# A decoder layer on eight cores: x loaded first, weights a pair ahead, squares dealt out, more staging

## The diff under test

1. Start: x of chunk 0 is issued ahead of the constants on SP; slot 1's weights on POOL wait for the last piece of x (before: for nothing), and so does all that stands behind them on POOL, chunk 1 of x and the next slots among it.
2. First tile: the squares of chunk 1 stand behind the second j of the first pair, no longer behind the fourth.
3. The memory norm's sums and apply, the scaling of pool_mix (pms) and the first K block become one step behind (1, 0); all later blocks move up by one half pair, and the last half pair of p1 stands behind the fold.
4. 19 staging buffers instead of 13. Two of the new ones lie over squares, four over the normed memory mhT.
5. In the up projection, where there is no `between`, the weights are issued one pair earlier in the order of POOL. In ffn1 of tiles 0 to 2 the next tile's sixteen squares are dealt out, one behind each j from the second pair on (`drip`), and its two norms' rest runs at (0, 1) and (0, 4) of p2. They have a third tot buffer, for which the arena grows by 1 KB.
6. `tail_hook` runs ones, stat and apply one group earlier. Its chains are 7 and 4 long instead of 8 and 5, so each has one ones-product more. In the scores the second chunk's apply comes four and four.

```diff
-NMST = 13
+NMST = 19
...
-    ARENA = 102 * 1024
+    ARENA = 103 * 1024
...
-    tot2 = [ov(f"tot{i}", 94 + i, [128, SUB], BF16) for i in range(2)]
+    tot3 = [ov(f"tot{i}", (94, 95, 102)[i], [128, SUB], BF16) for i in range(3)]
...
-    mst = [ov(f"mst{i}", 50 + i if i < 5 else 85 + i, [128, 512], BF16) for i in range(NMST)]
+    mst = [ov(f"mst{i}", 50 + i if i < 5 else 85 + i if i < 15 else 31 + i, [128, 512], BF16) for i in range(NMST)]
...
+    load_chunk(0, 1)
     S.dma("sp", [(small[:], small_d)], [], [const_b], "dma:const")
...
             (n0, n1)[s].sq(gi - 1)
-            if s == 1 and gi == 2:
+            if s == 1 and gi == 1:
                 n0.ones()
                 n0.stat()
-            if s == 1 and 4 <= gi <= 7:
-                n0.apply(2 * gi - 8, 2 * gi - 6)
+            if s == 1 and 3 <= gi <= 6:
+                n0.apply(2 * gi - 6, 2 * gi - 4)
...
+        ahead = 0 if between else 1
+        got = {}
         for pi, pair in enumerate(pairs):
-            loaded = [wload(w13_d[l][jp], key=("ffn", l, jp)) for jp in pair]
+            for jp in [jp for p in pairs[:pi + 1 + ahead] for jp in p]:
+                if jp not in got:
+                    got[jp] = wload(w13_d[l][jp], key=("ffn", l, jp))
...
+                        if pi == 0 and s == 0 and between and j == 1:
+                            deferred.pop(0)()
                         if s == 0 and j == (3 if between else 0):
                             run_deferred()
+                        if pi >= 1 and drip:
+                            drip.pop(0)()
...
+    def mem_rest():
+        mnorm.rest()
         S.op("dve", lambda e: e.tensor_tensor(
             out=pms[:], in0=pmf[:], in1=small[:, O_PSCALE:O_PSCALE + 4].unsqueeze(2).to_broadcast([128, 4, 128]),
             op=ALU.mult), CB + pmf_b, pms_b)
+
+    def pool_fold():
         st, sbuf = wload(wupb_d)
...
-        nx1 = xnorm(O_G_XA, 1, bank=4, chain=5)
+        nx1 = xnorm(O_G_XA, 1, bank=4, chain=4)
...
-                   ev_o, hook=tail_hook(xnorm(O_G_XA, 0), nx1))
+                   ev_o, hook=tail_hook(xnorm(O_G_XA, 0, chain=7), nx1))
...
-            if i < 3:
-                n1.apply((0, 3, 6)[i], (3, 6, 8)[i])
+            if i < 2:
+                n1.apply(4 * i, 4 * i + 4)
...
-    wpre(("ffn", 0, 1), w13_d[0][1])
+    wpre(("ffn", 0, 1), w13_d[0][1], [xin[0][1][7]])
...
-            mb = [mnorm.sq_all, mnorm.rest] + mem_blocks()
+            mb = mem_blocks()
+            mb = [mnorm.sq_all, lambda f=mb[0]: (mem_rest(), f())] + mb[1:]
...
-            na, nb_ = first_norm(0), first_norm(1)
-            hooks[(0, 1)].append(na.sq_all)
-            hooks[(0, 4)] += [na.rest, nb_.sq_all]
-            hooks[(0, 7)].append(nb_.rest)
+            na, nb_ = first_norm(0), first_norm(1, tk=2)
+            drip = [lambda n=n, kc=kc: n.sq(kc) for n in (na, nb_) for kc in range(8)]
+            hooks[(0, 1)].append(na.rest)
+            hooks[(0, 4)].append(nb_.rest)
```

More of the change, by code:

```diff
@@ L346, in v3, with load_chunk @@
         return st[:, 0:a * b].rearrange("p (a b) -> p a b", a=a)
+    def load_chunk(k, step=4, after=(), queue="sp"):
+        xt, xb = xin[k % 2]
+        for lo in range(0, 8, step):
+            S.dma(queue, [(xt[:, lo:lo + step, :], x_d[k, :, lo:lo + step, :])], after, xb[lo:lo + step], f"dma:x{queue}{k % 2}_{lo}")
+    load_chunk(0, 1)
     S.dma("sp", [(small[:], small_d)], [], [const_b], "dma:const")
@@ L625, in mem_blocks @@
         return out
-    def load_chunk(k, step=4, after=(), queue="sp"):
-        xt, xb = xin[k % 2]
-        for lo in range(0, 8, step):
-            S.dma(queue, [(xt[:, lo:lo + step, :], x_d[k, :, lo:lo + step, :])], after, xb[lo:lo + step], f"dma:x{queue}{k % 2}_{lo}")
     def first_norm(c, **kw):
@@ L983, in xattn, with scores_mm @@
         vos = [pre_issued.pop(("vo", half)) for half in range(2)]
-        def scores_mm(i):
+        def scores_mm(i, hps=(0, 1)):
             tk = slice(i * 128, (i + 1) * 128)
-            for hp in range(2):
+            for hp in hps:
                 bk, bb = psum_at((i % 3) * 2 + hp)
```

19 lines of the change are left out of this document (10 added, 9 removed).

## The program it belongs to

```python
x = x + 0.5 * swiglu(rmsnorm(x), ffn1)          # 1024 -> 2816 -> 1024: (silu(h w1) * (h w3)) w2
x = x + mixer(rmsnorm(x))                        # gated linear attention | causal pooling, gated merge
x = x + cross_attention(rmsnorm(x), rmsnorm(mem))  # 4 heads, 256 memory tokens
x = x + 0.5 * swiglu(rmsnorm(x), ffn2)
return rmsnorm(x)
```

## Where the time went without the edit

| | us |
|---|---|
| median of 3 runs (range) | 3176.84 (3176.16 to 3179.18) |
| the profiled execution's own time | 3181.13 |
| its span on core 0, the slowest | 3179.3 |
| spans of the eight cores | 3155.6 to 3179.3 |
| PE busy | 3105.6 (98%) |
| DVE busy | 1205.3 (38%) |
| ACT busy | 952.4 (30%) |
| POOL busy | 506.2 (16%) |

### One profiled run, no edit

How to read it: one execution, slowest core, us unless ns; L and a number is a source line. 1 busy time by engine, 2 the same in 40 slices (tenths; PEclk the granted TensorE clock), 3 DMA queues, 4 the chain that set the end, 5 groups by cost and what they waited for, 6 DMA issues and landing times.

```text
span 3179.3 us, 43187 instructions; the slowest of 8 cores (3155.6 to 3179.3 us)
## 1 busy us (share of the span) xinstructions
PE 3105.6 (98%) x15334; PEld 1446.6 (46%) x15334; DVE 1205.3 (38%) x1880; ACT 952.4 (30%) x1637; POOL 506.2 (16%) x573
## 2 busy tenths in 40 slices
PE   5989999999999999999999999999999999999998
PEld 2544454444444454444444445444444444544443
DVE  2222753621421374552242146363242226536212
ACT  3221452521311253351221135243132114525211
POOL 0002111300400221120220112022041021113002
PEclk9999999999999999999999999999999999999999
DMA  7696543253663634334384364234348345422534
GB/s 155 99 148 118 94 80 106 61 97 68 117 127 64 107 66 84 117 67 73 67 156 82 61 107 90 57 120 73 65 82 170 59 79 99 80 67 46 95 70 103
DMA packets 56784, 292.31 MB, mean 92 GB/s; under 512 B 5632, under 2 KB 11136, under 8 KB 32256
## 3 DMA queue, kind: packets, MB, share of 16 engines
q0 software_dynamic: 39024, 251.35, 43.7%
q1 hardware_dynamic: 17552, 38.21, 3.7%
HBM read 495.78 MB, written 22.02 MB: 163 GB/s over the span
## 4 chain that ended last, share of the span: by engine, by line
PE 92%; DMA 3%; DVE 3%; issue 1%; ACT 1%; POOL 0%; SPq 0%; DVEq 0%; ACTq 0%; POOLq 0%
PE psum_all L106 91%; DVE sb_hT L412 1%; DMA vo_s<-ov_mst 1%; PE psum_all L122 1%; DMA ov_xin<-x 1%; DMA sb_slot<-w_in 1%; DMA wpb_s<-ov_mst 0%; POOL ov_acc L388 0%; DMA sb_slot<-ffn_w 0%; DVE sb_xT L968 0%; SPq L134 0%; DVE ov_pwA L719 0%; DVE sb_xT L523 0%; DVE sb_xT L412 0%; DVE ov_kT L686 0%
## 5 line engine op out<-in xcount | busy, mean ns | idle before, releaser
L106 PE MATMUL psum_all<-sb_hT,sb_slot 128*128 128x512 bf16 x7680 | 1694.4, 380 | 10.3 <-DVE sb_hT L412 7.9
L106 PEld LDWEIGHTS psum_all<-sb_hT,sb_slot 128*128 128x128 bf16 x7680 | 749.9, 98 | 914.1 <-issue 27.7
L106 PE MATMUL psum_all<-ov_gated,sb_slot 128*128 128x512 bf16 x2816 | 614.7, 380 | 2.9 <-DMA sb_slot<-ffn_w 2.8
L506 DVE TENSOR_TENSOR ov_gated<-psum_all,ov_sl 128x512 bf16<-128x512 f32 x352 | 243.3, 691 | 906.9 <-PE psum_all L106 875.4
L503 ACT ACTIVATE ov_sl<-psum_all 128x512 bf16<-128x512 f32 x352 | 210.1, 597 | 933.3 <-PE psum_all L106 885.8
L106 PEld LDWEIGHTS psum_all<-ov_gated,sb_slot 128*128 128x128 bf16 x2816 | 276.1, 98 | 337.7 <-issue 8.5
L134 POOL DMA_DIRECT2D sb_slot<-ffn_w x176 | 94.9, 540 | 1427.5 <-PE psum_all L106 1421.5
L381 ACT ACTIVATE ov_sqt<-sb_xT 128x512 bf16<-128x512 f32 x224 | 140.0, 629 | 507.1 <-DVE sb_xT L527 200.6
L388 POOL TENSOR_TENSOR ov_acc<-ov_acc,ov_sqt 128x512 f32<-128x512 f32 x196 | 234.2, 1195 | 320.5 <-ACT ov_sqt L381 313.1
L106 PE MATMUL psum_all<-sb_slot,sb_hT 128*128 128x512 bf16 x1024 | 236.8, 379 | 6.7 <-DVE sb_hT L412 4.2
L412 DVE SCALAR_TENSOR_TENSOR sb_hT<-sb_xT,sb_small,ov_rstd 128x512 bf16<-128x512 f32 x192 | 141.3, 794 | 27.9 <-ACT ov_rstd L406 27.9
(11 more groups left out here) (138 smaller groups left out, 2010.6 us busy)
## 6 DMA issues: line engine op xcount, KB each, us to landing
sb_slot<-ffn_w POOLq DMA_DIRECT2D x88, 1024.0 KB, 10.2
sb_slot<-ffn_w POOLq DMA_DIRECT2D x88, 704.0 KB, 7.3
sb_slot<-w_in POOLq DMA_DIRECT2D x40, 1024.0 KB, 13.8
out<-sb_xT SPq DMA_DIRECT2D x14, 1024.0 KB, 11.4
ov_xin<-x SPq DMA_DIRECT2D x12, 1024.0 KB, 13.5
sb_slot<-w_up_a POOLq DMA_DIRECT2D x8, 1024.0 KB, 12.9
sb_slot<-w_mix_out POOLq DMA_DIRECT2D x8, 1024.0 KB, 11.5
sb_slot<-kq_s POOLq DMA_DIRECT2D x8, 1024.0 KB, 5.1
```

Of the source, the lines that this page charges most:

```text
L106: ("ins", (lambda e, o=o, l=l, r=r, st=st, sp=sp: e.matmul(o, l, r, start=st, stop=sp)), i == n - 1)
L506: S.op("dve", lambda e, b3=b3, slt=slt, j=j, s=s: e.tensor_tensor(out=gated[:, j, sl(s)], in0=b3[:], in1=slt[:], op=ALU.mult), [bb3, slb[0 ...
```

## On the chip

About level: a run takes 0.43% less time than it did.

The changed kernel takes 3162.72 us (median of 10 runs), the kernel before 3176.38 us beside it. The ratio is 0.9957, with a 95% interval of 0.9946 to 0.9968. So the change gains 13.7 us, or 0.43%. A later group of runs on another chip measured the same kernel again at 3162.48 us, ratio 0.9949 (0.9934 to 0.9963). The prediction said 3159.0 us, with 3150 to 3169 as its range.

The account below looks back on a forecast made before the run. TensorE was busy 98% of core 0's span, so only its idle or lower-clock time could be won. Core 0's terms summed to -20.1 us; 18 off the median 3176.84 gave 3159 us, range 3150 to 3169.

Parts of the forecast that it names:

- Step 3: Memory norm fused with first K block: TensorE idles 7.3 us, then half clock costs 1.5; +8.8 us, between +7.3 and +10.3.
- Step 5: Next tile's squares dealt out over the up projection: waits on the residual add go, -7.6 us, between -5 and -8.
- step 2: Second chunk's squares moved two groups ahead in the first tile: -4.6 us, between -4 and -5.5.
- step 4: Staging buffers and fold: the pms wait goes, -11.5 us, and down-projection waits, -4.2, on core 0; bounds -16 and -6.
- step 6: Tail norms one group earlier, scores' applies four and four: about -1 us in all, between -5 and +4.
- step 1: Start, x ahead of constants and second weight held back: gain given back, 0 us, between -4 and +3.
- second term: Start of the down projection: TensorE's 2.8 us weight wait and 1.3 us at half clock go, -4.2 us.
- I take 0: Weights' own late landings after the staging change: slots free about 17 us ahead of need, so no cost.
- the prediction's other sign of being wrong: The forecast would be wrong if TensorE waits on weight slots in the first 240 us.
- (b) to (e): Rivals: start pays too, 3155; fused step free, 3155; together 0.13; first-tile weights late, 3199, 0.04; nothing net, 3173, 0.07.
- (a): Rival: staging writes pile up again, one to a weight load; 10 us less gain on core 0, 3169 us; chance 0.14.

Follow-up runs that it names:

- e2: Changed kernel, but slot 1's weights no longer wait for the last piece of x: 3202.15 us, ratio 1.0004 to the kernel before.
- e1: Changed kernel with the constants issued ahead of x again, the second weight still held back: 3190.7 us, ratio 0.9964 to the kernel before.
- e10: Changed kernel with the second chunk's squares back at their old place: 3166.89 us, ratio 0.9963 to the kernel before.
- e3: Changed kernel with the memory norm inside the second pair, K block unmoved: median 3438.56 us, no ratio; mean span 9.5 us less than the changed kernel.
- e4: Changed kernel with 13 staging buffers instead of 19, pms still early: 3197.51 us, ratio 0.9975 to the kernel before.
- e9: Changed kernel with pms made late, in its old place, and 19 buffers: median 3402.8 us, no ratio; mean span 0.5 us more than the control.
- e5: Changed kernel with the next tile's squares back in the down projection: 3172.4 us, ratio 0.9986 to the kernel before.
- e6: Changed kernel with squares dealt out but up-projection weights issued with their own pair: 3241.39 us, ratio 1.0206 to the kernel before.
- e8: Changed kernel with the tail norms one group later again, chains 8 and 5: 3168.79 us, ratio 0.9976 to the kernel before.
- e7: Changed kernel with the scores' applies three, three and two again: 3161.26 us, ratio 0.9954 to the kernel before.

## Afterwards

### Why the prediction came out as it did

The time lies within the range, 3.7 us above the point; the gain is 13.7 us where some 18 were forecast. Steps 3 and 5 came as forecast and step 2 nearly so; step 4 had the effect, but one of its two causes would have done, and its second term was too large; step 6 was too small; and step 1, the start, was read from one late core.

*Step 1, the start: 0 expected; -2.9 on core 0, +6.8 on core 5, -0.3 on average.* The sum for the start (constants behind x, ones-products in one run near 24, first real matmul 29.5) named the right chain; the constants landed 2 to 4 us earlier than I had them (DVE's first cast of them starts at 18.8 to 20.5 us, against 22.5), so the run began at 20.2 to 21.8 us and the first matmul came at 26.2 to 28.0. The real error is one of reading. I took the start's cost from core 0, one of the late ones, and took the term over to all cores but core 6. Before, the start differed by 11.7 us between cores, two of which started at 20.2 and 21.1. The change ends this spread: it takes from the early cores what it gives to the late ones. By the prediction's own sign of being wrong, a start that moved by more than 3 us, this step failed on four of the eight cores (cores 4 to 7: 4.2, -6.8, 5.2 and -6.0 us). The parts are larger than their sum: holding back the second weight is worth 6.9 in mean span, the constants' place costs 4.7 (e2, e1).

*Step 2, the second chunk's squares: -4.6 expected; -5.0 on core 0, -3.8 on core 5, 2.9 in mean span by e10.* The mechanism held, with 4.1 us in wait and products. The one gap that stays is 4.06, not 3.8, and it is dearer than its length (see the last section).

*Step 3, the fused memory step: +8.8 expected; +9.2 measured, 9.5 by e3.* Right, and it is the dearest mistake of the change. The wait was 7.19 against 7.3 predicted; the half clock behind it took 2.0 against 1.5. The Trainium skill (ScalarE: Activation LUTs, "What ACT_TABLE_LOAD costs") has a drain of about 1380 ns on top of each switch's load. The load at 84.51 takes 1.28 us and Ln starts at 85.80, so the trace does not show it here, and the wait fits without it. Nor does it where ACT had just been busy: on the same core a square starts at 284.82 and takes 0.63, the load starts at 285.47 and Ln at 286.76.

*Step 4, fold and staging: -11.5 and -4.2 expected on core 0; -6.0 for the first on core 6.* The wait on pms went on every core. On core 0 the stretch from the second chunk's work to the down projection gained 2.6, which with step 3's 9.2 makes 11.8 against 11.5. On core 5 it is 9.2 - 3.7 = 5.5, its wait having been 4.05 with a half clock behind it (eight products in 3.57). The reason was only half right: the prediction gives both the buffers and the early pms; the runs show that either leaves at most 1.7 us of the wait (e4, e9), and that six buffers more are worth 1.3 us in mean span. Writes to DRAM do make ACT and DVE wait (e4, 33 us), but PE feels little of it. The second term was too large: of the slot wait of 2.8 there is still 1.33 on core 0 and 2.26 on core 5, where there was none before. "I take 0" for the late weights was a little low: 2.3 us on the slots for ffn_w and 2.9 for w_in on the slowest core. None of these waits lies in the first 240 us, the prediction's other sign of being wrong.

*Step 5, the squares dealt out: -7.6 expected; 8.2 in mean span by e5.* Right, the waits on the residual add fell from 6.1 to 1.0 on core 5, and the first eight applies take 5.39 us instead of 10.78. The condition named there, the pair ahead, was the strongest thing in the whole change: without it the time is 79 us longer (e6).

*Step 6, tails and scores: -1 expected; about -3 measured (5.7 won by the tails, e8; 2.9 lost in the scores, e7).* The wait on Pm was forecast at 0.7 in each tile and came at 0.92 in the first and 0.7 in the other three. The gain of the tails, 2.3 less 1.3 for added products, so 1.0 per tile and 4 in all, was mis-sized: 6.3 us in waits on core 0 and 5.7 in mean span (e8).

*The sum.* Core 6 was forecast at 3159.9 and came at 3159.8; core 0 at 3159.2 and came at 3156.5. That core 6 came so close is luck: its start gave 5.2 us instead of 1.4, and what lies behind the fold 5.2 instead of 8.6. The step that failed is the one from these two cores to the slowest: it took the gain of a late core for the gain of the kernel. By the prediction's own terms core 5 would have had 3158.5 + 0 - 4.6 + 8.8 - 6 - 7.6 - 1 = 3148.1, and it came at 3161.6, 13.5 more. The ledger above places them: 6.8 at the start, 0.8 at the second chunk, 0.9 at the memory norm and fold (3.7 lost, 2.8 expected), and 4.9 behind that (3.7 won, 8.6 expected), which is about the 5.2 us of its waits on weight slots. This compares two executions, and a core that is late in one can be early in the next; over many runs the mean over the cores fell by 10 us and the slowest core by 15. The forecast took some 18 off the median, while the mean fell by 10; that the error is only 3.7 us is probably owed in part to the evened starts, which no term of the sum holds. None of the rivals (b) to (e) occurred. Of (a) the part that could be seen held roughly, packets that alternate: in 215 to 230 on core 5 the queues moved 408 and 289 packets, while PE was busy throughout.

What stays open: why the cores' starts differed by 11.7 us before. It is not a property of certain cores, as the spans of the other runs show. Both halves of the start's edit make the spread smaller: 3.2 us with only the weight held back (e1), 4.0 with only x first (e2), 1.7 with both, each in one execution. Not tested are a late pms and 13 buffers together in the new order.

### What to carry to other kernels

When the time is that of the slowest of several cores, take every term of the sum on all of them and in more than one run: a stretch that differs between cores by more than the change is worth, here the start, decides which core is slowest, and an edit that evens it out wins on the late cores and loses on the early ones. A step fused for convenience must be looked at for what now stands between producer and consumer: the table load, Ln, Exp and eight applies need some 7 us, and 48 matmuls put between took away all of it. Where loads are issued from the queue that does other work as well, moving work into that queue and issuing the loads earlier are one edit; and where two remedies act on one wait, take one away at a time and then both before paying for either.

### What the runs showed of the hardware

After 7.2 us of idle PE the 32 matmuls behind it took 5.69 instead of 3.66 us, with a granted clock of 0.50 in 90 to 95, the lower of the two levels: a wait as long as this costs 2.0 us, about a quarter, on top of its length. The two short waits of the start of the down projection (2.26 and 1.33 us) left no such mark: behind the first of them 54 matmuls took 11.82 us, 0.219 each. The wait of 4.06 us ahead of the second chunk's matmuls did leave one. On core 5, after (us, busy of PE, PEld, DVE, ACT, POOL, granted clock, DMA share, GB/s):

```profile
52.00:56.00 4.00, 3.53 (x7) 0.62 (x6) 4.00 (x7) 0.00 (x0) 0.00 (x0) 0.50 0.99 231
```

The 20 matmuls behind this wait took 8.54 us, where 20 at 0.219 would take 4.4. DVE's applies pace the first eight of them too (it is busy for all of the 4 us), so how much of the loss is the clock's is not shown. But the place costs some 8 us in all, nearly as much as the memory norm's, and no run here tries to cover it.

Thirteen waits for hT of 0.5 us on average, in e8, were together worth 6 us, not much less than the three waits of 2 us on the residual add with what came with them (8.2 us, e5). Each alone is below what one looks at.

In 200 to 230 us on core 5, fourteen writes of 128 KB took a median of 13.4 us from issue to landing and four more 16.3, beside weight loads of 704 KB at 14.0 us. A small write took as long as a load of more than five times its size while both queues had work.
